# A gated unit spread later over the first projections, and four conditioning weights moved into the experts' loop

## The diff under test

In the first projections the steps of the gated unit are taken three or four items later on each engine, the low parts of the last three items are made by VectorE, and four conditioning items (`ada0` 20 to 23) leave the stage. Those four head the extras of the experts' loop of layer 0, and both layers' loops take an extra in every third step. In the list of VectorE a new entry `dve_mod0` (adding a bias to the columns of g2) stands behind the four; the stream of loads has no entry for it.

```diff
 def experts_and(layer, extra):
...
     for n in range(128 - LEAD):
         out.append((f"uv{layer}", n))
-        if n % 4 == 3 and extra:
+        if n % 3 == 2 and extra:
             out.append(extra.pop(0))
...
-          + [x for m in range(2, 16) for x in (("abin", AB_ORDER[m]), ("ada0", 6 + m))] + [("ada0", 22), ("ada0", 23)]
+          + [x for m in range(2, 16) for x in (("abin", AB_ORDER[m]), ("ada0", 6 + m))[:2 if m < 14 else 1]]
...
-          + experts_and(0, [("ada1", n) for n in range(24)])
+          + experts_and(0, [("ada0", n) for n in range(20, 24)] + [("ada1", n) for n in range(24)])
...
 # pe_ab
-            if m == 8:
+            if m == 12:
                 pe_unit_mix()
-            if m == 11:
+            if m == 14:
                 pe_unit_turn()
 # act_ab
-            if m == 6:
+            if m == 10:
                 act_unit_roots()
-            if m == 12:
+            if m == 15:
                 act_unit_hi()
 # dve_ab
-            else:
+            elif m < 13:
                 dve_ada("ada0", 7 + m, CR[:, :], mod0)
+            if m >= LATE:                                 # LATE = 13
+                dve_lo(ab, "abin", n, m)
...
-            if m == 5:
+            if m == 9:
                 dve_unit_norm()
-            if m == 7:
+            if m == 11:
                 dve_unit_v()
-            if m == 9:
+            if m == 13:
                 dve_unit_gate()
-            if m == 13:
+            if m == 15:
                 dve_unit_lo()
-        dve_ada("ada0", 23, CR[:, :], mod0)
-        dve_ada_end("ada0", 23, mod0[:, 16:48], prm("ab0")[:, 16:48], (16,))
+        dve_ada_end("ada0", 19, mod0[:, 16:40], prm("ab0")[:, 16:40], (16,))
 # pool_ab
-        for m in range(2, 16):
+        for m in range(2, LATE):
...
 # peer, u_lo_of(s), behind the low part of half u
-                if s % 4 == 3 and extra:
+                if s % 3 == 2 and extra:
                     extra.pop(0)()
...
+    def dve_mod0():
+        dve_ada_end("ada0", 23, mod0[:, 40:48], prm("ab0")[:, 40:48], ())
+
     peer(0, mod0[:, 40:48], (mod1[:, 8:16], mod1[:, 0:8]),
-         [lambda n=n: dve_ada("ada1", n, CR[:, :], mod1) for n in range(24)] + [dve_cond],
+         [lambda n=n: dve_ada("ada0", n, CR[:, :], mod0) for n in range(20, 24)] + [dve_mod0]
+         + [lambda n=n: dve_ada("ada1", n, CR[:, :], mod1) for n in range(24)] + [dve_cond],
          (97, pool_cond), (100, act_cond))
```

More of the change, by code:

```diff
@@ L690, in ab_of @@
         return [(i, *x[1:]) for i, x in enumerate(AB_GROUPS) if x[0] == n]
+    LATE = 13
     def rope_dst(r):
```

## The computation

```python
# conditioning: six vectors of 1024 for each layer, from c alone
sh1, sc1, g1, sh2, sc2, g2 = jnp.split((silu_c @ ada_w[i] + ada_b[i])[:, None, :], 6, axis=-1)
hx = modulate(xs, sh1, sc1)
# first projections (w_in gives q, k, v of the attention and gu, gv of the gated unit)
q_x, k_x, v_x, gu_x, gv_x = jnp.split(hx @ w_in, AB_SPLITS, axis=-1)
u = jax.nn.gelu(gu_x); v = layer_norm(jax.nn.gelu(gv_x), ln_g, ln_b)
s = jnp.einsum('gpq,bnqgc->bnpgc', w_s, v) + b_s.T[:, :, None]      # the gated unit
y = jnp.concatenate([attention(q, k, v), u * s], axis=-1) @ w_out
xs = layer_norm(alpha * xs + g1 * y); hx = modulate(xs, sh2, sc2)
# experts: every token picks 8 x 16 of 16384 experts, act = gelu(h . u), sum of gate * act * v
xs = layer_norm(alpha * xs + g2 * peer(hx), ...)                    # g2 is used only here
```

## Baseline

| what | before |
|---|---|
| median of 3 runs | 2812.69 us (2811.73 to 2813.64) |
| the profiled execution: time, span of its profile | 2812.73 us, 2811.4 us |
| TensorE busy | 2466.1 us (88%) |
| VectorE busy | 1914.4 us (68%) |
| ScalarE busy | 1303.7 us (46%) |
| GpSimd busy | 520.6 us (19%) |
| chain that ended last: TensorE, VectorE, ScalarE | 65%, 18%, 10% |
| mean granted clock of TensorE, share of 2.4 GHz | 0.943 |

### One profiled run, no edit

The page is one execution under the profiler, slowest core; times in us unless marked ns, Lnnn a source line. Parts: engine busy times, 40 slices in busy tenths (PEclk is TensorE's granted clock), DMA queues, the critical chain, the costliest instruction groups (busy, mean ns, idle before and its releaser), DMA issues.

```text
span 2811.4 us, 47803 instructions
## 1 busy us (share of the span) xinstructions
PE 2466.1 (88%) x19158; PEld 2213.9 (79%) x19158; DVE 1914.4 (68%) x3399; ACT 1303.7 (46%) x2194; POOL 520.6 (19%) x314
## 2 busy tenths in 40 slices
PE   7898787799999999878687799999999869767696
PEld 4895687699999999757687799999999659556695
DVE  3968698866666666554898766666666564556975
ACT  2326435754455454433437654554544344345313
POOL 2430062021112121000360111121211000012310
PEclk9999899899999999989899899999999989778898
DMA  7641342366666666534333365666656435122200
GB/s 290 252 184 56 120 144 98 105 215 221 212 223 216 219 217 214 177 135 146 109 136 106 124 221 212 224 213 222 216 214 215 161 132 176 54 105 90 90 1 16
DMA packets 64363, 455.53 MB, mean 162 GB/s; under 512 B 7136, under 2 KB 7264, under 8 KB 10640
## 3 DMA queue, kind: packets, MB, share of 16 engines
q1 hardware_dynamic: 60480, 438.40, 43.8%
q0 software_dynamic: 3664, 14.09, 1.4%
HBM read 451.41 MB, written 1.05 MB: 161 GB/s over the span
## 4 chain that ended last, share of the span: by engine, by line
PE 65%; DVE 18%; ACT 10%; issue 5%; POOL 1%; PEldq 0%; DMA 0%; DVEq 0%; PEld 0%; ACTq 0%; POOLq 0%
PE PS L294 64%; ACT rows L1457 2%; ACT HI L1527 2%; DVE route L1354 1%; DVE Y L2256 1%; DVE route L1351 1%; DVE route L1361 1%; DVE LO L524 1%; DVE route L1347 1%; DVE Cl L1554 1%; DVE Y L2258 1%; DVE route L1357 1%; DVE ring L329 1%; DVE route L1394 1%; ACT HI L1211 1%
## 5 line engine op out<-in xcount | busy, mean ns | idle before, releaser
L294 PE MATMUL PS<-h_part,HI 128*128 128x256 f32 x4800 | 899.8, 288 | 57.5 <-DVE LO L524 33.0
L294 PEld LDWEIGHTS PS<-h_part,HI 128*128 128x128 f32 x4800 | 779.2, 196 | 78.7 <-issue 36.6
L294 PE MATMUL PS<-h_part,LO 128*128 128x256 f32 x2400 | 687.5, 286 | 0.0
L294 PEld LDWEIGHTS PS<-h_part,LO 128*128 128x128 f32 x2400 | 469.9, 196 | 0.0
L1483 POOL TENSOR_TENSOR TMP<-TMP,gT 128x512 f16<-128x512 f16 x192 | 227.8, 1186 | 1094.2 <-DVE TMP L1475 1094.2
L294 PE MATMUL PS<-HI,Ch 128*128 128x512 f32 x1024 | 340.9, 414 | 23.9 <-DVE Cl L1554 23.9
L1527 ACT CAST HI<-ring 128x1024 fp32r<-128x1024 f32 x256 | 267.9, 1047 | 196.3 <-PE PS L294 196.3
L1663 DVE TENSOR_TENSOR LO<-ring,HI 128x1024 fp32r<-128x1024 f32 x200 | 244.8, 1224 | 111.5 <-ACT HI L1527 106.7
L1651 DVE TENSOR_TENSOR LO<-ring,HI 128x1024 fp32r<-128x1024 f32 x200 | 245.1, 1226 | 109.6 <-ACT HI L1211 109.6
L294 PE MATMUL PS<-LO,Ch 128*128 128x512 f32 x1024 | 317.9, 392 | 0.0
L294 PE MATMUL PS<-HI,Cl 128*128 128x512 f32 x1024 | 316.6, 390 | 0.0
(11 more groups left out here) (370 smaller groups left out, 3810.6 us busy)
## 6 DMA issues: line engine op xcount, KB each, us to landing
ring<-w_uv SPq DMA_DIRECT2D x200, 1024.0 KB, 4.9
ring<-w_ada SPq DMA_DIRECT2D x40, 1024.0 KB, 5.2
ring<-w_up SPq DMA_DIRECT2D x28, 1024.0 KB, 4.9
ring<-w_down SPq DMA_DIRECT2D x28, 1024.0 KB, 4.8
ring<-w_ad SPq DMA_DIRECT2D x24, 1024.0 KB, 5.1
ring<-w_abin SPq DMA_DIRECT2D x16, 1024.0 KB, 4.9
ring<-w_wq SPq DMA_DIRECT2D x16, 1024.0 KB, 5.0
ring<-w_min SPq DMA_DIRECT2D x16, 1024.0 KB, 5.0
```

Source lines behind the costliest of these rows:

```text
L294: return pe.matmul(out, lhsT, rhs, start=start, stop=stop)
```

## On the chip

Slower: a run takes 2.9% more time than it did.

The changed kernel takes 2894.4 us (median, 2892.9 to 2897.59) against 2813.07 us on the same chip: a ratio of 1.0291, 95% interval 1.0273 to 1.0309, so about 81 us slower. The prediction was 2874 us, 2835 to 2900.

What follows compares the result with a forecast made beforehand. TensorE was taken as the limit nearly everywhere, the change acting where VectorE's order makes it wait. 2812.7 less 4.5 us in the projections plus 66 in layer 0's loop: about 2874 us, 8 times in 10 between 2835 and 2900.

Steps and rivals of the forecast that it cites:

- The main cause: Layer 0's experts' loop: `dve_mod0` has no load, so `ada1` items are read three steps late and hold loads; some 66 us lost.
- each of 23 periods loses about 3 us: Layer 0's experts' loop: every four-item period runs about 3 us over TensorE's 18.3 us; some 66 us in all.
- held cycle: Layer 0's loop: conditioning item, load landing, cast, low part and two hurried steps together take about 21.3 us.
- The landing of the held load: Layer 0's loop: the second of two loads, the `uv`, lands in about 7.1 to 7.5 us.
- The two steps that VectorE and ScalarE then hurry through: Layer 0's loop: two more steps of these engines, estimated from their instructions at 4.7 to 5 us each.
- the slack of some 5 us: Layer 0's loop: TensorE's slack of some 5 us is used up once, before the periods lose time.
- The step behind the last projection: End of the projections: the gated unit's last high and low part come there; about 2.5 us given back.
- about 7 us gained: Projections: without the gated unit's roots the cast starts earlier and TensorE's half clock goes; about 7 us gained.
- The first half of the term: Projections: without the gated unit's roots ahead of it, the cast starts some 4 us earlier.
- The second half: Projections: the half clock that the windows show from 114 to 120 us goes too.
- The rival: Layer 0's loop keeps its pace within 18.3 us, only projections count: about 2808 us; chance of a faster kernel 0.09.
- That layer 1 would not change: Layer 1's experts' loop: same spacing without the shift, so loads stay a step ahead; no change.

## Looking back

### Why the prediction was right, and which terms were off

- **The main cause was the predicted one.** One entry too many in VectorE's list, the bias addition of g2, shifts the list against the stream of loads. Each conditioning item is then read three steps after its place. A period of four items, as many as the ring has slots, puts the next conditioning load into the slot still held, and the `uv` behind it in the queue waits too, though it is needed in the very next step. With the bias addition taken in the same entry as the item before it, and nothing else changed, the kernel took 2810.35 us instead of 2894.4; with an empty entry alone put into the kernel before, at the new spacing, it took 2896.85. Layer 0's loop took 596.6 us before, and 681.4, 597.0 and 680.0 us in the changed kernel and in these two. With the entry put behind the twelfth of the 24 late items, the kernel took 2848.02 us, so the loss goes by the number of late items. The whole kernel came out 20 us above the forecast of 2874 us, near the upper end of its range.
- **The loss in the loop was sized at 66 us and measured 84.8.** The number of periods, 23, was right; mis-sized was the step "each of 23 periods loses about 3 us": 84.8 / 23 = 3.7 us. The prediction set a held cycle of 21.3 us (from one conditioning load to the next) against three steps of TensorE at 6.11 us, 18.3 us. The cycle takes 22.0 on average. The prediction's own terms add up to 21.2 to 22.2, so it took nearly the lowest of each. The landing of the held load was put at 7.1 to 7.5 us; it came to 7.1 in one period and 8.4 in the next, and to about 7.4 on average (22.0 less the other parts). The two steps that VectorE and ScalarE then hurry through, estimated at 4.7 to 5 us each, took 4.77, and the 0.37 us between the issues of the two loads was not in the sum. A difference between two long times (22.0 - 18.3) is small, so 0.7 us on the cycle moved the loss by a quarter. The sum has a small slip too: 23 times 3, less the slack of some 5 us, is 64 and not 66. The slack fits the runs, but none tests it alone: with only the last twelve of 24 items late, 11 held loads cost 37.7 us, and the next twelve cost (2894.4 - 2848.02) / 12 = 3.86 each; 11 x 3.86 - 37.7 = 4.8 us, a rough estimate from medians that spread by some us.
- **The projections were forecast to gain 4.5 us and gave about 3.** The kernel with the bias addition taken in the same entry as the item before it, whose remaining difference is the whole change without the shift, is 3.05 us faster by medians, with an interval that touches no change (0.9981 to 1.0). The step behind the last projection was sized about right: 2.5 us given back by the forecast, 1.97 measured. The term "about 7 us gained" was too large: from its first product to its last, the old stage took 166.3 and 165.3 us in two traces, the new one 162.4 (the changed kernel), 160.1 and 160.5 in three, on average 4.8 us less. The first half of the term held: the cast that was to start some 4 us earlier started 3.8 earlier in the changed kernel, counted from the first product. The second half, that the half clock goes, held only in part. Before, the granted clock was 0.50 of full speed, the lower of the levels 1.2 and 2.4 GHz, from 114 to 120 us. After, it was 0.72, a mean between the two levels, in 98 to 104 us and again in 110 to 116, beside TensorE's own waits for GpSimd's low parts; in the kernel with the bias addition moved it was 0.77 and 1.00 there. What keeps the cast from starting earlier still is a VectorE that runs late. After, one of its conditioning operations took 5.01 us from 95.75 us on, behind a low part of GpSimd that ran from 95.12 to 99.68, and the next one 1.22 us; the cast comes behind that, at 102.63 us. The Trainium skill, SBUF — State Buffer, section "SBUF: two separate sides", has VectorE operations with two inputs in SBUF and GpSimd operations that read SBUF exclude each other on a shared pair of ports for a whole instruction; the stretched operation here has two such inputs, the low part reads SBUF too, and 5.01 against 1.22 us agrees.
- **The rival, that the loads land soon enough or the engines catch up within TensorE's 18.3 us (a kernel of about 2808 us), fell.** They do hurry: 4.77 us a step against 6.11. But the hurry of VectorE and ScalarE begins only when the held `uv` has landed and been cast, about 8.5 us after the conditioning load is issued, and two steps at 4.77 and the item's own 2.4 us do not fit in the rest.
- **That layer 1 would not change was right:** its loop took 597.6 us before and 596.6 after, at the same spacing but in step. Denser extras were not the cost; in layer 0, too, 28 of them in step left the loop at 597.0 us.

### What to carry to other kernels

Where one engine issues loads through a ring in a fixed order and another reads them by a list of its own, the two lists must have the same entries at the same places: work that has no load belongs in the entry of the load before it. Check above all whether the spacing of a rare item makes its period equal to the ring's length, since then it always meets its own slot, and one late reader holds every load behind it. That the spacing matters is read from the code: no run here has the shift at another spacing or with another ring. To size such a hold, walk the closed cycle from one release to the next with measured durations and compare it with the pace of the limiting engine; busy shares don't show it, as all engines' went down here (TensorE's from 88% to 86%).

### What the runs showed of the hardware that was not expected

- Two loads of 1 MB issued 0.37 us apart on one queue swap their fate with their order. In the changed kernel the conditioning item goes first and lands in 4.8 us (median), and the held `uv` behind it in 7.1 and 8.4 us in two neighbouring periods; with the list in step the conditioning item goes second and lands in 7.0 (median). Which of the two is needed first mattered more here than the total traffic, 190 GB/s in the slow loop and 226 GB/s in the one in step.
- Behind the held `uv` a third load goes out 0.76 us later and lands later still: in 10.1 us in both of these periods. The longest landing from 600 to 1140 us was 10.2 us, against 8.4 us with the list in step. Why the held load takes 7.1 us in one period and 8.4 in the next was not tried.
